# Stick-breaking values and forget gates as one token-major product of 264 columns, pooled features inside the forgetting attention

## The chip, the cores and the metric

One core of one Trainium2 chip runs the whole kernel. The metric is device microseconds of one execution; the kernel before takes 1484.4 us (median of 3 runs, 1484.27 to 1484.52). Five engines work side by side, each on its own in-order queue: TensorE (PE; its weight loads are shown as PEld), VectorE (DVE), ScalarE (ACT), GpSimd (POOL) and SyncE (SP, here only DMA issues).

## The reference, cut to what matters

Two layers over 512 tokens of width 1024. The change is in the first one, which makes eleven slices of one projection, runs three mixers on them, and adds the result to the residual stream.

```python
IN_SPLITS = (FOX_W, FOX_W, FOX_W, FOX_W,   # fq fk fv fg: 512 each
             FOX_HEADS,                    # ff: 8 forget gates
             POOL_W, POOL_W,               # px pg: 256 each
             SB_W, SB_W, SB_W, SB_W)       # sq sk sv sg: 256 each

def hybrid_layer(x, ...):
    h = rms_norm(x, norm_g)
    proj = jnp.einsum('bsd,de->bse', h, w_in)
    (fq, fk, fv, fg, ff, px, pg, sq, sk, sv, sg) = jnp.split(proj, idx, axis=-1)
    fq = rms_norm(to_heads(fq, FOX_HEADS), q_norm_g)
    fk = rms_norm(to_heads(fk, FOX_HEADS), k_norm_g)
    log_f = jax.nn.log_sigmoid((ff + b_f).astype(jnp.float32)).transpose(0, 2, 1)
    # logit[t,s] = q.k/sqrt(D) + c[t] - c[s], c = cumsum(log_f), s <= t, softmax over s
    fox_out = from_heads(forgetting_attention(fq, fk, fv, log_f)) * jax.nn.silu(fg)
    # (trailing mean over 2, 4, 8, 16 tokens minus px) @ w_pool, scaled
    pool_out = multiscale_pool(px, w_pool, pool_scale) * jax.nn.silu(pg)
    # A[t,s] = sigmoid(z_ts) * prod_{s<j<t} (1 - sigmoid(z_tj)), s < t
    sb_out = from_heads(stick_breaking_attention(sq, sk, sv)) * jax.nn.silu(sg)
    return x + concat([fox_out, pool_out, sb_out]) @ w_out
```

The second block (matrix memory, sliding-window attention, two MLPs with per-layer embeddings) is untouched.

## The kernel before

Activations lie transposed, features on the 128 partitions and 512 tokens along a row. Every fp32 product is made of three matmuls on parts in reduced fp32: high by high, high activation by low weight, low activation by high weight (`A_hi`, `A_lo`, `W_hi`, `W_lo`). Weights come in 238 blocks of 128 x 1024 from one stream, in the order in which `lay_out` puts them: SP fetches a block, POOL splits it into high and low (L534, L536) into one of four slots, PE uses it, and the slot is free again when PE has counted the block in `block_done`.

A feature-major tile is 128 output features for all tokens: one block, 8 depth steps of three matmuls with 512 moving columns, into one of four banks of PSUM (`product`, L644 to L646). A token-major product (`value_product`, L669 to L671) has activations as the stationary operand and weights as the moving one, and gives values with tokens on partitions, as the attentions need them.

The order is written out by hand, per engine, and kept together by semaphores; `PHASES` counts the blocks and reads of each phase. Around the change it is:

- `raw_product`: phase `qk1`, 8 tiles of queries and keys on un-normed input. DVE scales each by the norm (`scaled_qk`, L1831) while it also makes `A_lo` (L1742).
- phase `sbfg1`: 11 feature-major tiles in the order ff, sq, sq, sk, sk, px, px, fg x4. The ff tile has 8 useful columns of weights; the other 120 are zeros. ACT evicts each tile. After tiles 1, 3, 5 and 7 PE adds two head norms each (`head_norm`, L807 and L808: the mean of squares of one 128-row tile of q or k). For each of the 8 tiles, ACT then takes a square root (`head_sd`, L1303), DVE a reciprocal (L1866) and a product (L1869), which raises `qk_normed`.
- `pe.wait_ge(qk_normed, 8)`, then phase `v1`: the forgetting attention's values, token-major, 96 matmuls of 512 columns into banks 4 to 7. Banks 4 and 5 are those that the head norms use.
- Beside `v1`, ACT and DVE turn ff into a running sum in three bf16 parts (`fox_gates`), and ACT's queue issues six small DMAs that spread them over the rows of `NEG_C`. PE waits for those (`fox_gates_in`) ahead of the attention.
- `forgetting_attention`: 12 steps; inside stand two feature-major tiles of phase `late1` (`late_tile`, L975 to L977), sv's two tiles. ACT evicts them to `SQ` (`late_value`).
- `stick_breaking`: PE turns sv's tiles (`turn_late_values`, L985, two groups of four 128 x 128 transposes), DVE copies them to `V1` (`store_late_values`, L1878), and four more late tiles (sg, pg) stand between its steps. DVE averages px (`pool`) ahead of its own part.

The wait on which a good deal turns stands between two products:

```python
from_a("sbfg1", "norm", lambda i: [head_norm(i), head_norm(i + 1)] if i in (0, 2, 4, 6) else None)
pe.wait_ge(qk_normed, 8)
value_product("v1", v1_summed)
pe.wait_ge(fox_gates_in, 96)
```

`product` calls `beside(i - 1)` behind tile `i`, so the pair for `i` stands behind tile `i + 1`.

Of the kernel before, what the change touches and what calls it, by code (L numbers as in the profile page):

```python
# [19 lines left out]
F32 = mybir.dt.float32  # L20
# [7 lines left out]
P = 128  # L28
T = 512
# [147 lines left out]
def build(nc, x, weights, constants, params, positions, ple_in, out):  # L177
    with ExitStack() as ctx:
# [6 lines left out]
        def sem(name):  # L185
            return ctx.enter_context(nc.semaphore(name))
# [27 lines left out]
        with ExitStack() as part:  # L214
            QK = sb("QK", [P, 8, T], F32, part)

            SBQ, SBK = sb("SBQ", [P, 2, T], F32, part), sb("SBK", [P, 2, T], F32, part)
            PX = sb("PX", [P, 2, PAD + T], F32, part)
            with ExitStack() as sub:
                SQ_hi, SQ_lo = sb("SQ_hi", [P, 2, T], F32R, sub), sb("SQ_lo", [P, 2, T], F32R, sub)  # L220
            V1 = sb("V1", [P, NT, 6, P], F32, part)
            with ExitStack() as sub:
                R_hi, R_lo = sb("R_hi", [P, KD, T], F32R, sub), sb("R_lo", [P, KD, T], F32R, sub)
                RSTD = sb("RSTD", [P, T], F32, sub)
            G1 = sb("G1", [P, 8, T], F32, part)
            WIN, POOLED = sb("WIN", [P, 2, PAD + T], F32, part), MIX
            with ExitStack() as sub:
                NEG_C = sb("NEG_C", [P, FOX_HEADS, T], BF16, sub)
                with ExitStack() as prelude:
                    FF = sb("FF", [FOX_HEADS, 3, T], F32, prelude)  # L230
                    FF_PART = sb("FF_PART", [FOX_HEADS, 3, T], BF16, prelude)

                PR, PT = sb("PR", [P, 2, T], F32, sub), sb("PT", [P, 4, T], F32, sub)
                SHARE, TO_TURN = sb("SHARE", [P, T], F32, sub), sb("TO_TURN", [P, T], F32, sub)
                MINUS_R = sb("MINUS_R", [P, 2, P], F32R, sub)
            with ExitStack() as sub:
                ATT = sb("ATT", [P, 2, PACKED], F32, sub)
            with ExitStack() as sub:
                SP_lo = sb("SP_lo", [P, 2, PACKED], F32R, sub)
                SP_hi = sb("SP_hi", [P, 2, PACKED], F32R, sub)  # L240
            with ExitStack() as sub:
                ANG, TURN = sb("ANG", [P, T], F32, sub), sb("TURN", [P, T], F32, sub)
                ROT_TMP = sb("ROT_TMP", [P, T], F32, sub)
# [67 lines left out]
        act_own, dve_own = sem("act_own"), sem("dve_own")  # L311
        turned = sem("turned")
        v1_summed, v2a_summed, v2b_summed = sem("v1_summed"), sem("v2a_summed"), sem("v2b_summed")
        v3_summed = sem("v3_summed")
        v_ready = sem("v_ready")

# [235 lines left out]
        def _(pe):  # L552
# [105 lines left out]
            def value_product(phase, finished):  # L658
# [22 lines left out]
                for t in range(NT):  # L681
                    for k in (2 * b, 2 * b + 1):
                        done = multiply(b, t, k)
                    done.then_inc(block_done if t == NT - 1 else finished, 1)

            def window_values(between):

# [292 lines left out]

            def turn_late_values(i):

                pe.wait_ge(by_act, PLAN["late1"].before + 1 + i)
                for t in range(NT):
                    mm = pe.transpose(PS[:, 6 + i, t * P:t * P + P], SQ[:, i, t * P:t * P + P], const("ident"))  # L985
                mm.then_inc(turned, 1)

            def stick_breaking():
# [46 lines left out]

                late = PLAN["late1"].before
                turn_late_values(0)
                scores(0)
                turn_late_values(1)
                pe.wait_ge(minus_in, 1)  # L1040
                pe.wait_ge(v_ready, 1)
                late_tile(2, 6)
                pe.wait_ge(v_ready, 2)
                late_tile(3, 7)
# [185 lines left out]
        def _(act):  # L1230
# [60 lines left out]

            def take_fox_gates(bank):
                act.activation(FF[:, 0, :], bank[0:FOX_HEADS], ACT.Identity, bias=param("b_f", 0, slice(0, FOX_HEADS))).then_inc(by_act, 1)

            def fox_gates():
                act.wait_ge(by_act, PLAN["sbfg1"].act_before + 1)
                log_one_plus_exp(FF[:, 1, :], FF[:, 0, :]).then_inc(fox_soft, 1)

# [12 lines left out]

            def gates_sb_pool(i, bank, at):
                if not isinstance(i, int) or i >= 7:
                    act.activation(G1[:, i - 7, :], bank, ACT.Copy).then_inc(by_act, 1)
                elif i == 0:
                    take_fox_gates(bank)
                else:
                    sb_pool(i - 1, bank, at)
# [9 lines left out]
            def sb_pool(i, bank, at):  # L1328
                if i < 2:
                    act.activation(SBQ[:, i, :], bank, ACT.Copy, scale=QK_SCALE).then_inc(by_act, 1)  # L1330
                elif i < 4:
                    act.activation(SBK[:, i - 2, :], bank, ACT.Copy).then_inc(by_act, 1)
                else:
                    act.activation(PX[:, i - 4, PAD:], bank, ACT.Copy).then_inc(by_act, 1)

# [28 lines left out]
            def forgetting_attention():  # L1364
# [19 lines left out]
                for g in range(FOX.steps):  # L1384
                    exponent(g, 0)
                    exponent(g, 1)
                    if g == 0:
                        late_value(0)
# [49 lines left out]
            def stick_breaking():  # L1438
# [33 lines left out]

                late_value(1)
                softplus_pair(0)
# [25 lines left out]

            def late_value(i):

                ph = PLAN["late1"]
                act.wait_ge(qk_ms, 8)
                act.wait_ge(block_done, ph.first + i + 1)
                act.activation(SQ[:, i, :], PS[:, (SPREAD_BANK, 2)[i], :], ACT.Copy).then_inc(by_act, 1)

# [164 lines left out]
            for n in (0, 1):  # L1672
                head_squares(n)
            sums("sbfg1", gates_sb_pool)
            act.wait_ge(by_act, PLAN["v1"].before)
# [61 lines left out]
        def _(dve):  # L1737
# [62 lines left out]
            def first_norm():  # L1800
# [25 lines left out]
                low_part(KD - 1, 0, MIX[:, (KD - 1) % 2, :])  # L1826
                scaled_qk(KD - 1)

            def scaled_qk(i):
# [185 lines left out]
            def pool(c):  # L2015

                if c == 0:
                    dve.wait_ge(by_act, PLAN["sbfg1"].act_before + 7)
                    own(dve.memset(WIN[:, :, 0:PAD], 0.0))
# [325 lines left out]
            forgetting_attention()  # L2345
            store_late_values()
            pool(0)
# [47 lines left out]
def lay_out(a):  # L2395
# [36 lines left out]
    def col(v, at=0):  # L2432
        c = np.zeros((P, 1), np.float32)
        c[at:at + v.size, 0] = v
        return c

    b_gates = col(a["a_b_igate_2"][0])
# [6 lines left out]
    parts = {  # L2444
        "norm_g": _columns(a["norm_g"]), "b_f": col(a["b_f"][0]),
        "q_norm_g": np.concatenate([a["q_norm_g"][0]] * 2)[:, None],
# [36 lines left out]
```

## Time and profile before

| | |
|---|---|
| runs | 1484.27, 1484.40, 1484.52 us |
| profiled execution, span from first to last instruction | 1484.1 us |
| median less span | 0.3 us |
| PE busy, matmuls | 1475.0 us (99%), 7150 |
| DVE, ACT, POOL busy | 708.6 (48%), 435.8 (29%), 902.7 us (61%) |
| mean granted clock of TensorE | 0.999 of full speed |
| stretches of the first layer (us from the span's start) | qk1 to 56.7, sbfg1 to 120.3, v1 to 142.1, forgetting attention to 191.7, stick-breaking to 238 |

The page lists one time for the profiled execution, its span. A matmul's record is longer than the distance to the next one, since matmuls overlap in the array; what one costs in a row of many is the distance from start to start. A row such as `x4` merges neighbours of one kind.

### The profile page before, as it was taken

To read this page: it belongs to the slowest core of one execution; us is meant where nothing else is said; L and a number is where in the kernel's file an instruction comes from. 1 tells how busy PE (TensorE), PEld (TensorE's weight loads), DVE (VectorE), ACT (ScalarE), POOL (GpSimd) and SP (SyncE) were. 2 spreads that over 40 slices of the span, in tenths; PEclk is the share of its full clock that TensorE was granted. 3 is DMA by queue.
4 is the path that set the end of the run, shared out by engine and by line. 5 is a ranking of instruction groups with operands and counts; after the bars stand their busy time and mean duration, and the time that the engine had idled before them with its cause. 6 is when DMAs were issued, how large, how long until landed. Compare 5 with 4: busy or idle time off the path is not lost.

```text
span 1484.1 us, 19739 instructions
## 1 busy us (share of the span) xinstructions
PE 1475.0 (99%) x7150; PEld 1199.4 (81%) x7150; DVE 708.6 (48%) x863; ACT 435.8 (29%) x884; POOL 902.7 (61%) x719
## 2 busy tenths in 40 slices
PE   9999999999999999999999999999999999999999
PEld 7888677888888888888888888867888888888887
DVE  5674658350046676003541284877777300552253
ACT  3242665141123422001210053766152100221032
POOL 7766035486633597666776656810659666777653
PEclk9999999999999999999999999999999999999999
DMA  6323011233311233332333322400323333233322
GB/s 208 110 89 101 22 44 57 85 100 99 99 58 56 86 108 105 99 99 89 96 99 99 99 71 86 128 30 15 100 72 113 100 99 98 89 97 99 99 85 86
DMA packets 37315, 132.72 MB, mean 89 GB/s; under 512 B 4304, under 2 KB 4736, under 8 KB 37248
## 3 DMA queue, kind: packets, MB, share of 16 engines
q1 hardware_dynamic: 36576, 129.52, 28.2%
q10 hardware_dynamic: 672, 2.23, 0.4%
q8 instruction: 51, 0.84, 0.2%
q14 instruction: 16, 0.13, 0.0%
HBM read 129.59 MB, written 2.10 MB: 89 GB/s over the span
## 4 chain that ended last, share of the span: by engine, by line
PE 97%; ACT 2%; DVE 1%; DMA 0%; issue 0%; SPq 0%; ACTq 0%
PE PS L644 22%; PE PS L645 22%; PE PS L646 22%; PE PS L595 3%; PE PS L596 3%; PE PS L577 3%; PE PS L826 2%; PE PS L669 1%; PE PS L670 1%; PE PS L671 1%; PE PS L1105 1%; PE PS L918 1%; PE PS L933 1%; PE PS L790 1%; PE PS L788 1%; PE PS L789 1%
## 5 line engine op out<-in xcount | busy, mean ns | idle before, releaser
L536 POOL TENSOR_TENSOR W_lo<-W_raw,W_hi 128x1024 fp32r<-128x1024 f32 x238 | 600.5, 2523 | 19.9
L533 POOL TENSOR_TENSOR HOLD<-HOLD 1x1 f32<-1x1 f32 x238 | 63.5, 267 | 544.9 <-PE PS L646 302.4
L644 PE MATMUL PS<-A_hi,W_hi 128*128 128x512 f32 x904 | 352.3, 390 | 0.1
L646 PE MATMUL PS<-A_lo,W_hi 128*128 128x512 f32 x904 | 351.8, 389 | 0.0
L645 PE MATMUL PS<-A_hi,W_lo 128*128 128x512 f32 x904 | 351.7, 389 | 0.0
L534 POOL TENSOR_SCALAR W_hi<-W_raw 128x1024 fp32r<-128x1024 f32 x238 | 247.4, 1040 | 0.0
L644 PEld LDWEIGHTS PS<-A_hi,W_hi 128*128 128x128 f32 x904 | 169.7, 188 | 36.9 <-issue 0.8
L644 PE MATMUL PS<-H_hi,W_hi 128*128 128x512 f32 x512 | 199.2, 389 | 0.0
L645 PE MATMUL PS<-H_hi,W_lo 128*128 128x512 f32 x512 | 199.2, 389 | 0.0
L646 PE MATMUL PS<-H_lo,W_hi 128*128 128x512 f32 x512 | 199.2, 389 | 0.0
L646 PEld LDWEIGHTS PS<-A_lo,W_hi 128*128 128x128 f32 x904 | 169.7, 188 | 35.3
L645 PEld LDWEIGHTS PS<-A_hi,W_lo 128*128 128x128 f32 x904 | 169.7, 188 | 34.9
L2186 DVE TENSOR_TENSOR H_lo<-SQR,H_hi 128x512 f32 (+1 forms) x64 | 122.1, 1908 | 57.9 <-ACT H_hi L1619 57.9
L1616 ACT ACTIVATE RELU<-PS 128x512 f32<-128x512 f32 x64 | 38.0, 594 | 308.3 <-PE PS L646 300.2
L2184 DVE TENSOR_TENSOR SQR<-RELU 128x512 f32<-128x512 f32 x64 | 81.5, 1273 | 80.0 <-ACT RELU L1616 80.0
L644 PEld LDWEIGHTS PS<-H_hi,W_hi 128*128 128x128 f32 x512 | 96.1, 188 | 20.1
L646 PEld LDWEIGHTS PS<-H_lo,W_hi 128*128 128x128 f32 x512 | 96.1, 188 | 19.9
L645 PEld LDWEIGHTS PS<-H_hi,W_lo 128*128 128x128 f32 x512 | 96.1, 188 | 19.8
L2123 DVE TENSOR_TENSOR X<-X,PS 128x512 f32<-128x512 f32 x32 | 21.9, 688 | 170.7 <-PE PS L646 170.6
L2120 DVE SCALAR_TENSOR_TENSOR X<-X,PS 128x512 f32<-128x512 f32 x24 | 16.4, 688 | 173.7 <-PE PS L646 167.7
L1579 ACT ACTIVATE SQ<-X 128x512 f32<-128x512 f32 x28 | 17.8, 636 | 198.5 <-DVE X L2123 176.2
L595 PE MATMUL PS<-A_hi,W_hi 128*128 128x512 f32 x141 | 56.0, 397 | 1.0 <-ACT A_hi L1599 1.0
(346 smaller groups left out, 2045.7 us busy)
## 6 DMA issues: line engine op xcount, KB each, us to landing
W_raw<-in_weights SPq DMA_DIRECT2D x238, 512.0 KB, 3.5
X<-in_x SPq DMA_DIRECT2D x4, 512.0 KB, 7.3
out<-X SPq DMA_DIRECT2D x7, 256.0 KB, 4.2
RELU<-in_ple_in ACTq DMA_DIRECT2D x2, 512.0 KB, 3.6
CONST<-in_constants ACTq DMA_DIRECT2D x1, 849.5 KB, 6.5
PARAM<-in_params SPq DMA_DIRECT2D x1, 320.5 KB, 8.8
SIN<-in_positions ACTq DMA_DIRECT2D x1, 256.0 KB, 3.8
out<-X SPq DMA_DIRECT2D x2, 128.0 KB, 1.7
```

The source lines that it names most:

```text
L533: pool.tensor_tensor(HOLD[:, 1 + s:2 + s], HOLD[:, 0:1], HOLD[:, 0:1], ALU.add)
L534: pool.tensor_scalar(W_hi[:, s, :], W_raw[:, r, :], 1.0, 1.0, ALU.mult, ALU.mult).then_inc(w_hi, 1)
L536: pool.tensor_tensor(W_lo[:, s, :], W_raw[:, r, :], W_hi[:, s, :].bitcast(F32), ALU.subtract).then_inc(w_lo, 1)
L577: done = pe.matmul(PS[:, i, :], W_hi[:, slot, k * P:k * P + P], moving, start=False, stop=k == KD - 1)
L595: pe.matmul(PS[:, i, :], W_hi[:, slot, w], moving, start=k == 0, stop=False)
L596: pe.matmul(PS[:, i, :], W_lo[:, slot, w], moving, start=False, stop=False)
L644: pe.matmul(PS[:, bank, :], W_hi[:, slot, w], hi[:, kk, :], start=first, stop=False)
L645: pe.matmul(PS[:, bank, :], W_lo[:, slot, w], hi[:, kk, :], start=False, stop=False)
L646: done = pe.matmul(PS[:, bank, :], W_hi[:, slot, w], lo[:, kk, :], start=False, stop=last)
L1616: act.activation(RELU[:, slot, :], bank, ACT.Relu).then_inc(by_act, 1)
L2184: dve.tensor_tensor(SQR[:, slot, :], RELU[:, slot, :], RELU[:, slot, :], ALU.mult).then_inc(h_sq, 1)
L2186: dve.tensor_tensor(H_lo[:, i, :], SQR[:, slot, :], H_hi[:, i, :].bitcast(F32), ALU.subtract).then_inc(h_lo, 1)
```

## The change

sv and ff become one token-major product ahead of `sbfg1`: a new phase `sbv1` of three blocks, of which each holds three depth steps of 264 moving columns (256 of sv, 8 of ff; the third block has two). Its 96 matmuls (3 parts x 8 depth steps x 4 token tiles) use banks 0 to 3. ACT evicts sv straight into `V1` and the 8 gate columns into `FFT`, which DVE clears first. One transpose on PE turns `FFT` back to gates by tokens, and ACT takes it into `FF` in four small instructions (`take_fox_gates`). `sbfg1` falls from 11 tiles to 8 (sq, sq, sk, sk, fg x4), with the head norms behind the same tile numbers as before. px's two tiles take the place of sv's inside the forgetting attention (`late_pool`). The eight transposes of sv and DVE's two copies go away. There are still 238 weight blocks.

```diff
-PHASES = [("qk1", 8, 1, "dve"), ("sbfg1", 11, 1, "act"), ("v1", 4, 1, "act"),
+PHASES = [("qk1", 8, 1, "dve"), ("sbv1", 4, 0.75, "act"), ("sbfg1", 8, 1, "act"), ("v1", 4, 1, "act"),
           ("late1", 6, 1, "act"), ("out1", 8, 1, "dve"),
...
+            def values_and_gates():
+                ph, stage_at = PLAN["sbv1"], KD * A_STAGE["norm"]
+                def multiply(k, t):
+                    slot, tokens = (ph.first + k // SBV_TILES) % W_SLOTS, slice(t * P, t * P + P)
+                    w = slice(k % SBV_TILES * SBV_WIDTH, (k % SBV_TILES + 1) * SBV_WIDTH)
+                    bank = VALUE_BANKS["sbv1"][t]
+                    if k == 0:
+                        reader, count = ph.bank_read[bank]
+                        pe.wait_ge(sums_read[reader], count)
+                    out = PS[:, bank, 0:SBV_WIDTH]
+                    pe.matmul(out, A_hi[:, k, tokens], W_hi[:, slot, w], start=k == 0, stop=False)
+                    pe.matmul(out, A_hi[:, k, tokens], W_lo[:, slot, w], start=False, stop=False)
+                    return pe.matmul(out, A_lo[:, k, tokens], W_hi[:, slot, w], start=False, stop=k == KD - 1)
...
+            def turn_fox_gates():
+                pe.wait_ge(by_act, PLAN["sbv1"].before + NT)
+                pe.transpose(PS[:, GATE_BANK, 0:P], FFT[:].rearrange("p t c -> p (t c)"), const("ident")).then_inc(ff_turned, 1)
...
-            def turn_late_values(i):
-                pe.wait_ge(by_act, PLAN["late1"].before + 1 + i)
-                for t in range(NT):
-                    mm = pe.transpose(PS[:, 6 + i, t * P:t * P + P], SQ[:, i, t * P:t * P + P], const("ident"))
-                mm.then_inc(turned, 1)
...
             raw_product()
-            from_a("sbfg1", "norm", lambda i: [head_norm(i), head_norm(i + 1)] if i in (0, 2, 4, 6) else None)
+            values_and_gates()
+
+            def beside_gates(i):
+                if i == 0:
+                    turn_fox_gates()
+                if i == 1:
+                    pe.wait_ge(ff_taken, NT)
+                if i in (0, 2, 4, 6):
+                    head_norm(i)
+                    head_norm(i + 1)
+
+            from_a("sbfg1", "norm", beside_gates)
             pe.wait_ge(qk_normed, 8)
             value_product("v1", v1_summed)
...
+            def values_and_gates():
+                ph = PLAN["sbv1"]
+                act.wait_ge(ff_zeroed, 1)
+                for t in range(NT):
...
+                    act.activation(V1[:, t, NT:NT + 2, :], PS[:, bank, 0:2 * P].rearrange("p (g c) -> p g c", g=2), ACT.Copy)
+                    act.activation(FFT[:, t, 0:FOX_HEADS], PS[:, bank, 2 * P:SBV_WIDTH], ACT.Copy).then_inc(by_act, 1)
+
+            def take_fox_gates():
+                act.wait_ge(ff_turned, 1)
+                for t in range(NT):
+                    rows = slice(t * P // NT, t * P // NT + FOX_HEADS)
+                    act.activation(FF[:, 0, t * P:t * P + P], PS[rows, GATE_BANK, 0:P], ACT.Identity,
+                                   bias=param("b_f", 0, rows)).then_inc(ff_taken, 1)
...
-            def store_late_values():
-                for i in range(2):
-                    dve.wait_ge(turned, i + 1)
-                    dve.tensor_copy(V1[:, :, NT + i, :],
-                                    PS[:, 6 + i, :].rearrange("p (t f) -> p t f", t=NT)).then_inc(v_ready, 1)
...
-    stream = [_blocks(w) for w in (fq, fk, ff, sq, sk, px, fg)] + [_token_blocks(fv)]
-    stream += [_blocks(w) for w in (sv, sg, pg, a["w_out"][0], gates2, wm[:, 0:1024])]
+    stream = [_blocks(w) for w in (fq, fk)] + [values]
+    stream += [_blocks(w) for w in (sq, sk, fg)] + [_token_blocks(fv)]
+    stream += [_blocks(w) for w in (px, sg, pg, a["w_out"][0], gates2, wm[:, 0:1024])]
```

Two places of the order on PE. The first is the end of `sbfg1`, where the last pair of head norms (L807 and L808 before, L844 and L845 now) and the first matmul of `v1` (L669 before, L670 now) stand. Before:

```order
L646 MATMUL PS<-A_lo,W_hi 128x512
L807 MATMUL PS<-SQ_hi,HEAD_MEAN_R 128x512 [waits qk_normed,qk_lo]
L808 MATMUL PS<-SQ_lo,HEAD_MEAN_R 128x512
L807 MATMUL PS<-SQ_hi,HEAD_MEAN_R 128x512 [waits qk_normed,qk_lo]
L808 MATMUL PS<-SQ_lo,HEAD_MEAN_R 128x512
L644 MATMUL PS<-A_hi,W_hi 128x512 [waits w_lo,sums_read_act]
...
L669 MATMUL PS<-W_hi,A_hi 128x512 [waits w_lo,qk_normed]
```

The three dots are three whole tiles, 72 matmuls with the one shown. Now, at the same place:

```order
L647 MATMUL PS<-A_lo,W_hi 128x512
L844 MATMUL PS<-SQ_hi,HEAD_MEAN_R 128x512 [waits qk_normed,qk_lo]
L845 MATMUL PS<-SQ_lo,HEAD_MEAN_R 128x512
L844 MATMUL PS<-SQ_hi,HEAD_MEAN_R 128x512 [waits qk_normed,qk_lo]
L845 MATMUL PS<-SQ_lo,HEAD_MEAN_R 128x512
L670 MATMUL PS<-W_hi,A_hi 128x512 [waits w_lo,qk_normed]
L671 MATMUL PS<-W_lo,A_hi 128x512
```

The first matmul of `v1`, with the same wait, stands right behind the last head norm.

The second is the start of the new product, behind the last matmul of `raw_product` (L827); `sums_read_dve` is what DVE raises when it has scaled a tile of queries or keys and so freed its bank. Now:

```order
L827 MATMUL PS<-R_hi,W_lo 128x512
L699 MATMUL PS<-W_hi,A_hi 128x264 [waits sums_read_dve,w_lo,a_lo]
L700 MATMUL PS<-W_lo,A_hi 128x264
L701 MATMUL PS<-W_hi,A_lo 128x264
L699 MATMUL PS<-W_hi,A_hi 128x264 [waits sums_read_dve]
```

Four token tiles take four banks within the first depth step, so the fourth group of three waits for the last of the eight tiles that DVE scales; before, the fourth bank was first needed three tiles later.

## Rows read from the trace of the kernel before

**Rows 1.** The page: busy time of the engines, and the chain that ended last

```profile
PE 1475.0 (99%) x7150; PEld 1199.4 (81%) x7150; DVE 708.6 (48%) x863; ACT 435.8 (29%) x884; POOL 902.7 (61%) x719
...
PE 97%; ACT 2%; DVE 1%; DMA 0%; issue 0%; SPq 0%; ACTq 0%
```

**Rows 2.** Waits of PE: for whom, us in total, times, longest

```profile
PE PS L762 <- ACT R_hi L1280: 1.9, 1, 1.9
PE PS L744 <- DVE MEAN L1745: 1.5, 1, 1.5
PE PS L595 <- ACT A_hi L1599: 1.0, 4, 0.2
```

**Rows 3.** Timeline of PE, first and last of v1's 96: start us, us, what

```profile
120.30 0.39 PE L669 MATMUL PS<-W_hi,A_hi 128*128 128x512 f32 x1
...
141.83 0.39 PE L671 MATMUL PS<-W_hi,A_lo 128*128 128x512 f32 x1
```

**Rows 4.** Timeline of PE, second and last of 48 matmuls with 256 moving columns

```profile
958.86 0.28 PE L696 MATMUL PS<-W_lo,B_hi 128*128 128x256 f32 x1
...
964.37 0.28 PE L697 MATMUL PS<-W_hi,B_lo 128*128 128x256 f32 x1
```

**Rows 5.** Timeline of PE, two neighbours with 384 moving columns

```profile
206.39 0.33 PE L1009 MATMUL PS<-SP_hi,MINUS_R 128*128 128x384 f32 x1
206.56 0.34 PE L1012 MATMUL PS<-SP_hi,MINUS_R 128*128 128x384 f32 x1
```

**Rows 6.** Timeline of PE, the two groups of transposes and what follows each

```profile
191.66 0.60 PE L985 MATMUL PS<-CONST,SQ 128*128 128x128 f32 x4
192.19 2.43 PE L997 MATMUL PS<-SBQ,SBK 64*128 64x512 f32 x16
...
195.01 0.61 PE L985 MATMUL PS<-CONST,SQ 128*128 128x128 f32 x4
195.37 0.48 PE L975 MATMUL PS<-A_hi,W_hi 128*128 128x512 f32 x1
```

**Rows 7.** Timeline of PE, the last head norm and the matmul behind it

```profile
103.74 0.40 PE L808 MATMUL PS<-SQ_lo,HEAD_MEAN_R 128*128 128x512 f32 x1
103.97 0.39 PE L644 MATMUL PS<-A_hi,W_hi 128*128 128x512 f32 x1
```

**Rows 8.** Timeline of DVE, from the seventh reciprocal to the eighth product

```profile
104.43 3.36 DVE L1866 RECIPROCAL PS<-MIX 128x512 f32<-128x512 f32 x1 [2.41 <-ACT MIX L1303]
107.83 0.75 DVE L1869 SCALAR_TENSOR_TENSOR QK<-QK,PARAM,PS 128x512 f32<-128x512 f32 x1
108.50 3.35 DVE L1866 RECIPROCAL PS<-MIX 128x512 f32<-128x512 f32 x1
111.88 0.75 DVE L1869 SCALAR_TENSOR_TENSOR QK<-QK,PARAM,PS 128x512 f32<-128x512 f32 x1
```

**Rows 9.** Stretches of PE at the start: busy us (count), granted clock, DMA share, GB/s

```profile
7.00:8.00 1.00, 0.00 (x0) 1.00 0.96 340
8.00:9.00 1.00, 0.33 (x1) 1.00 1.01 381
...
10.00:11.00 1.00, 1.00 (x3) 0.50 1.02 410
...
12.50:13.00 0.50, 0.50 (x3) 0.98 1.04 419
```

**Rows 10.** Timeline of PE at the start: two matmuls there, idle before in brackets

```profile
8.68 1.94 PE L762 MATMUL PS<-R_hi,W_hi 128*128 128x512 f32 x3 [1.85 <-ACT R_hi L1280]
...
11.26 0.63 PE L749 MATMUL PS<-R_hi,W_lo 128*128 128x512 f32 x1
11.69 0.63 PE L762 MATMUL PS<-R_hi,W_hi 128*128 128x512 f32 x1
```

**Rows 11.** Timelines of PE, DVE and POOL where the new product will start

```profile
56.73 0.39 PE L644 MATMUL PS<-A_hi,W_hi 128*128 128x512 f32 x1
...
56.93 0.69 DVE L1831 TENSOR_TENSOR QK<-PS,RSTD 128x512 f32<-128x512 f32 x1 [0.23 <-PE PS L790]
...
52.66 2.90 POOL L536 TENSOR_TENSOR W_lo<-W_raw,W_hi 128x1024 fp32r<-128x1024 f32 x1
```

**Rows 12.** Timelines of ACT and PE: after the first pair of head norms; 128 columns

```profile
71.53 0.59 ACT L1330 ACTIVATE SBQ<-PS 128x512 f32<-128x512 f32 x1
...
74.00 0.39 PE L644 MATMUL PS<-A_hi,W_hi 128*128 128x512 f32 x1
...
146.00 0.37 ACT L1372 ACTIVATE PR<-PS,SMALL 128x128 f32<-128x128 f32 x1 [1.64 <-DVE SMALL L1905]
```

**Rows 13.** Timeline of ACT's queue: the six DMAs of the gates

```profile
125.76 4.52 ACTq L1683 DMA_DIRECT2D NEG_C<-FF_PART  x6
```

More of the change, by code:

```diff
@@ L57 @@
 PACKED = 2 * T + 2 * P
+SBV_TILES, SBV_WIDTH, GATE_BANK = 3, 2 * P + 8, 3
 OUT1_ORDER = (0, 1, 2, 3, 6, 7, 4, 5)
@@ L229, in build @@
                 with ExitStack() as prelude:
+                    FFT = sb("FFT", [P, NT, P // NT], F32, prelude)
                     FF = sb("FF", [FOX_HEADS, 3, T], F32, prelude)
@@ L311, in build @@
         act_own, dve_own = sem("act_own"), sem("dve_own")
-        turned = sem("turned")
+        sbv_summed, ff_zeroed, ff_turned, ff_taken = (sem(n) for n in ("sbv_summed", "ff_zeroed", "ff_turned", "ff_taken"))
         v1_summed, v2a_summed, v2b_summed = sem("v1_summed"), sem("v2a_summed"), sem("v2b_summed")
         v3_summed = sem("v3_summed")
-        v_ready = sem("v_ready")
         zeroed, hold_set = sem("zeroed"), sem("hold_set")
@@ L684, in value_product @@
                     done.then_inc(block_done if t == NT - 1 else finished, 1)
+            def values_and_gates():
[11 more added lines that the diff above has]
+                    return pe.matmul(out, A_lo[:, k, tokens], W_hi[:, slot, w], start=False, stop=k == KD - 1)
+                for k in range(KD):
+                    pe.wait_ge(a_lo, stage_at + k + 1)
+                    if k % SBV_TILES == 0:
+                        pe.wait_ge(w_lo, ph.first + k // SBV_TILES + 1)
+                    if k // SBV_TILES == KD // SBV_TILES:
+                        continue
+                    for t in range(NT):
+                        done = multiply(k, t)
+                    if k % SBV_TILES == SBV_TILES - 1:
+                        done.then_inc(block_done, 1)
+                for t in range(NT):
+                    for k in range(KD // SBV_TILES * SBV_TILES, KD):
+                        done = multiply(k, t)
+                    done.then_inc(block_done if t == NT - 1 else sbv_summed, 1)
+            def turn_fox_gates():
+                pe.wait_ge(by_act, PLAN["sbv1"].before + NT)
+                pe.transpose(PS[:, GATE_BANK, 0:P], FFT[:].rearrange("p t c -> p (t c)"), const("ident")).then_inc(ff_turned, 1)
             def window_values(between):
@@ L1290, in first_norm @@
                     split(MIX[:, k % 2, :], k, 0, mix_ready, k + 1)
-            def take_fox_gates(bank):
-                act.activation(FF[:, 0, :], bank[0:FOX_HEADS], ACT.Identity, bias=param("b_f", 0, slice(0, FOX_HEADS))).then_inc(by_act, 1)
+            def values_and_gates():
+                ph = PLAN["sbv1"]
+                act.wait_ge(ff_zeroed, 1)
+                for t in range(NT):
+                    if t < NT - 1:
+                        act.wait_ge(sbv_summed, t + 1)
+                    else:
+                        act.wait_ge(block_done, ph.last)
+                    bank = VALUE_BANKS["sbv1"][t]
+                    act.activation(V1[:, t, NT:NT + 2, :], PS[:, bank, 0:2 * P].rearrange("p (g c) -> p g c", g=2), ACT.Copy)
+                    act.activation(FFT[:, t, 0:FOX_HEADS], PS[:, bank, 2 * P:SBV_WIDTH], ACT.Copy).then_inc(by_act, 1)
+            def take_fox_gates():
+                act.wait_ge(ff_turned, 1)
+                for t in range(NT):
+                    rows = slice(t * P // NT, t * P // NT + FOX_HEADS)
+                    act.activation(FF[:, 0, t * P:t * P + P], PS[rows, GATE_BANK, 0:P], ACT.Identity,
+                                   bias=param("b_f", 0, rows)).then_inc(ff_taken, 1)
             def fox_gates():
-                act.wait_ge(by_act, PLAN["sbfg1"].act_before + 1)
+                act.wait_ge(ff_taken, NT)
                 log_one_plus_exp(FF[:, 1, :], FF[:, 0, :]).then_inc(fox_soft, 1)
@@ L1310, in head_squares, with gates_sb @@
                 act.activation(PS[:, 6 + i % 2, :], QK[:, i, :], ACT.Square).then_inc(qk_sq, 1)
[L1312 to L1316, printed above, removed]
-                else:
-                    sb_pool(i - 1, bank, at)
+            def gates_sb(i, bank, at):
+                if i >= 4:
+                    act.activation(G1[:, i - 4, :], bank, ACT.Copy).then_inc(by_act, 1)
+                elif i < 2:
+                    act.activation(SBQ[:, i, :], bank, ACT.Copy, scale=QK_SCALE).then_inc(by_act, 1)
+                else:
+                    act.activation(SBK[:, i - 2, :], bank, ACT.Copy).then_inc(by_act, 1)
+                if i == 1:
+                    take_fox_gates()
                 if i in (0, 2, 4, 6):
@@ L1326, in gates_sb_pool @@
                     fox_gates()
[L1328 to L1334, printed above, removed]
             def token_values(phase, finished, dst):
@@ L1673, in _ @@
                 head_squares(n)
-            sums("sbfg1", gates_sb_pool)
+            values_and_gates()
+            sums("sbfg1", gates_sb)
             act.wait_ge(by_act, PLAN["v1"].before)
@@ L1827, in first_norm @@
                 scaled_qk(KD - 1)
+                dve.memset(FFT[:], 0.0).then_inc(ff_zeroed, 1)
             def scaled_qk(i):
@@ L2015, in pool @@
             def pool(c):
+                dve.wait_ge(by_act, PLAN["late1"].before + c + 1)
                 if c == 0:
-                    dve.wait_ge(by_act, PLAN["sbfg1"].act_before + 7)
                     own(dve.memset(WIN[:, :, 0:PAD], 0.0))
@@ L2345, in _ @@
             forgetting_attention()
-            store_late_values()
             pool(0)
@@ L2435, in col @@
         return c
+    b_f = sum(col(a["b_f"][0], t * P // NT) for t in range(NT))
     b_gates = col(a["a_b_igate_2"][0])
```

25 lines of the change are left out of this document (12 added, 13 removed).

## The prediction

> **What bounds the kernel now.** I read the page first: PE is busy for 1475.0 of 1484.1 us, no other engine above 61%, and the chain that ended last is 97% PE [rows 1]. Then the waits of PE: the longest is 1.9 us and stands at the start, and the rest together is a few us [rows 2]. So PE is never starved behind the first 10 us: what the change takes from PE's queue is gained in full, and any wait that it adds is paid in full, since nothing later has slack to give it back. The question is therefore two sums on one engine, columns and waits. The timelines give both. A stream of 512-column matmuls starts one every (141.83 - 120.30) / 95 = 0.2266 us [rows 3], one of 256 columns every (964.37 - 958.86) / 46 = 0.1198 us [rows 4].
>
> **Columns taken away.** `sbfg1` loses three tiles (ff and the two of px), and px takes sv's places inside the forgetting attention, one tile for one. Net, 3 x 24 = 72 matmuls of 512 columns go: 72 x 0.2266 = 16.3 us.
>
> **Columns added.** 96 matmuls of 264 columns. No row has 264; between the two streams above each further column costs (0.2266 - 0.1198) / 256 = 0.0004 us, so one takes 0.1198 + 8 x 0.0004 = 0.123 us, and 96 take 11.8 us. From below, 0.1198 each is 11.5 us; from above, two neighbours of 384 columns start 0.17 us apart [rows 5], 16.3 us in all. I take 0.123, since 264 is 8 columns from one row and 120 from the other. The columns give 16.3 - 11.8 = 4.5 us.
>
> **Transposes.** The two groups of four go: from the start of each to the start of what follows it is 0.53 and 0.36 us [rows 6], 0.9 us together. One transpose of the gates is added: a quarter of such a group is 0.13, the whole of the shorter one 0.36; I take 0.2. Gain 0.7 us. PE's work thus shrinks by 5.2 us. If that were all, the time would be 1479.2.
>
> **The start of the new product.** Its fourth group of matmuls waits for the last scaling by DVE, which ended at 56.93 + 0.69 = 57.62; PE began what followed `raw_product` at 56.73 and needs 9 x 0.123 = 1.1 us for the three groups ahead, until 57.84 [rows 11]. The cover is 0.2 us: cost nothing, 0.3 at most. The last split that POOL had finished by then ended at 52.66 + 2.90 = 55.56 [rows 11]; it is the third block behind `qk1`, since slots are filled four blocks ahead, so the weights of all three new blocks lie ready. The number of blocks, and so of SP's DMAs, is unchanged. ACT's eight new evictions stand where it waited for PE, and DVE's clearing of `FFT` where it waited for ACT.
>
> **The gates on their way.** PE waits for `ff_taken` ahead of tile 3. In the trace ACT started the eviction that stands ahead of the four new instructions at 71.53 and PE the tile after next at 74.00 [rows 12]. The eviction takes 0.59 and the four, at no more than the 0.37 of a 128-column instruction [rows 12], 1.5: done at 73.6. Cost nothing, with 0.4 us to spare; without that cover, tenths.
>
> **The wait that loses its cover.** This decides. PE may start `v1` only when all eight `qk_normed` are in. The last pair of head norms still stands behind tile 7; before, three more tiles followed, now `v1` does. In the trace the last head norm gave way to the next matmul at 103.97 [rows 7]. From there the chain went ACT square root, DVE reciprocal at 104.43, product, reciprocal, product, ended at 111.88 + 0.75 = 112.63 [rows 8]. Three tiles hid it: `v1` began at 120.30 [rows 3], 7.7 us after the chain had ended. Without them PE stands from 103.97 to 112.63, with the signal some 8.7 us, and with nothing in its queue that may pass. Neither ACT nor DVE gets less to do in that chain, and the pairs keep their distance of two tiles, so it is no shorter. From both sides: one reciprocal that someone else spared would take off 3.4, and I see none; nothing on ACT or DVE stands newly in it.
>
> **TensorE's clock behind the wait.** At the start of this trace PE stood idle for 1.85 us, up to 8.68 [rows 10], and the granted clock fell to 0.50, the 1.2 GHz level, with the first matmuls, and was back at 0.98 and more only in the stretch from 12.50 [rows 9]. Matmuls of 512 columns started 0.43 us apart in it [rows 10]. The new gap is four to five times as long, in front of `v1`'s dense matmuls. From 8.68 to 12.50 is 3.8 us, in which PE does the work of half that time: 1.9 us lost if it all falls behind the gap; nothing lost if the level holds; if the low stretch were a third longer, 2.5. I take 1.8, by the row.
>
> The Trainium skill (TensorE: Matmul & The Clock Gate, "Why this matters for your kernels") warns against idle gaps of TensorE between bursts of matmuls, since its clock falls in them, and so speaks against this change as it is laid out. By that rule the 1.8 us belong in the sum; without it, and if the low stretch at the start belonged to the start alone, the sum would end 1.8 us earlier. The trace agrees, by the one gap that it has (a granted clock of 0.50 behind 1.85 us).
>
> **Sum.** -4.5 (columns) -0.7 (transposes) +8.7 (wait) +1.8 (clock) = +5.3 us on the profiled execution's 1484.1. The median of the runs is 0.3 above it, 1484.4, and I add to that: **1489.7 us**.
>
> **What is late next.** The gates' DMAs. ACT's queue issued them until 125.76 + 4.52 = 130.28 [rows 13], by a chain on DVE that begins behind the eighth product and so moves with the wait. `v1` now ends at 112.7 + 96 x 0.2266 = 134.4 on the same scale, later still with the low clock. They have 4 us to land: no cost. Px in sv's places is evicted by the same kind of instruction, and DVE, rid of two copies, begins its averages earlier; PE waits for them nowhere in the trace.
>
> **The rivals.**
>
> *The clock holds.* The wait is there, but the level stays at 2.4 GHz or is back at once: 1484.4 + 3.5 = 1487.9. Against it stands the one gap in the trace, much shorter, behind which it fell [rows 9, 10].
>
> *The wait is hidden after all, and the time falls.* The mechanism would be the chain behind the last head norm: if it took under 5.2 us instead of 8.7, the columns would win; that is, if one of the two reciprocals (3.36 and 3.35) fell away or ran beside the other. Gone altogether, the time is 1479.2. For it speaks only that POOL will have little to do in the new gap, so that DVE is nearly alone; against it that the two reciprocals are 6.7 us of DVE's own work [rows 8], and that PE's order has nothing to put between.
>
> *264 columns cost more than their share.* At the 384-column spacing the columns give nothing [rows 5], and the sum is 1489.7 + 4.5 = 1494.2. Against it: in the stream of 256 no matmul starts late [rows 4]. A smaller form, in which the covers of 0.2 and 0.4 us above give way, adds under 1 us.
>
> *The change doesn't do what it says.* PE's order shows 96 matmuls of 264 and eight tiles, so this is left at nothing.
>
> **How the numbers follow.** The forecast (wait and low clock) has 0.79; the clock holds 0.10; the 264 columns cost more or a small cover gives way by over 1 us 0.06; the chain is hidden 0.05. What this kernel's measurement can tell from no change is about 0.2%, 3.0 us: slower means above 1487.4, faster below 1481.4. Slower takes the forecast, the dear columns and nine tenths of "the clock holds", which lies only 0.5 above the bound: 0.94. Within 0.2% falls the rest of that case and half of a shortened chain: 0.03. Faster: 0.03. The range: the forecast's own ends are a wait of 8.5 to 8.9, columns and transposes of 4.8 to 5.5 and a clock of 1.0 to 2.5, which at the far ends are 1484.4 + 8.5 - 5.5 + 1.0 = 1488.4 and 1484.4 + 8.9 - 4.8 + 2.5 = 1491.0; it is drawn down to 1487.7 to take in the clock that holds.
>
> **What would show it.** Right: in the timeline of PE an idle of 8 to 9 us ahead of the first matmul of `v1`, released by DVE's product on `QK`; behind it a granted clock of 0.5 for about 3 us; the new matmuls 0.123 us apart; the gap from `raw_product` to the first tile 11.8 us; no other new wait of PE above 0.5 us. Wrong: `v1` beginning within a microsecond or two of the last head norm, which would make it faster; new matmuls 0.17 apart; or a wait of PE for the gates' DMAs or for `ff_taken`.

## The result, and the profile after

The changed kernel takes 1490.38 us (median of 6 runs, 1489.81 to 1490.66), the kernel before 1485.53 (6 runs, 1484.27 to 1487.18): a ratio of 1.0035, with a 95% interval of 1.0025 to 1.0044. In a second set of runs, on one chip, it was 1491.62 against 1484.59, a ratio of 1.0043 (1.0029 to 1.0057). The change makes the kernel slower, by some 5 us in the first set and 7 in the second; most of what lies between the two comes from the start of the execution, as stands below.

The page of the changed kernel answers to [rows 1]. From it, the busy time of the engines, two lines of the 40 slices, and the chain that ended last:

```profile
PE 1471.3 (99%) x7167; PEld 1197.4 (80%) x7167; DVE 704.3 (47%) x862; ACT 436.8 (29%) x893; POOL 901.4 (61%) x719
...
PE   9997999999999999999999999999999999999999
...
PEclk9998999999999999999999999999999999999999
...
PE 95%; ACT 2%; DVE 1%; POOL 1%; DMA 1%; issue 0%; SPq 0%; ACTq 0%
```

PE is busy for 3.7 us less than before, yet the span is 3.5 us longer (1487.6 against 1484.1). One slice, the fourth, is not full, and the clock sags in the same slice. The waits of PE (engine, tile and line that waited, who released it: total, times, longest), which answer to [rows 2], say what stands there:

```profile
PE PS L670 <- DVE QK L1918: 8.6, 1, 8.6
...
PE PS L799 <- ACT R_hi L1317: 0.4, 1, 0.4
PE PS L825 <- POOL W_lo L537: 0.2, 1, 0.2
```

The first line is new: the first matmul of `v1` waits 8.6 us for DVE's product on `QK`, the last head norm. No other wait is new, but for 0.2 us at L825 in the first product. PE's timeline from the last head norm on (start, duration, engine, line; in brackets the idle time ahead and what ended it), to be read against [rows 7] and [rows 3]:

```profile
113.74 0.39 PE L845 MATMUL PS<-SQ_lo,HEAD_MEAN_R 128*128 128x512 f32 x1
122.69 0.80 PE L670 MATMUL PS<-W_hi,A_hi 128*128 128x512 f32 x1 [8.56 <-DVE QK L1918]
123.28 0.63 PE L671 MATMUL PS<-W_lo,A_hi 128*128 128x512 f32 x1
123.71 0.63 PE L672 MATMUL PS<-W_hi,A_lo 128*128 128x512 f32 x1
```

Nothing of `sbfg1` is left behind the last head norm, and the first matmuls of `v1` start 0.43 us apart, not 0.23. DVE's timeline in the same stretch shows that the chain itself did not change; the last three rows are of the gates' chain that follows on DVE:

```profile
114.44 3.36 DVE L1915 RECIPROCAL PS<-MIX 128x512 f32<-128x512 f32 x1 [2.41 <-ACT MIX L1357]
117.83 0.75 DVE L1918 SCALAR_TENSOR_TENSOR QK<-QK,PARAM,PS 128x512 f32<-128x512 f32 x1
118.50 3.35 DVE L1915 RECIPROCAL PS<-MIX 128x512 f32<-128x512 f32 x1
121.89 0.75 DVE L1918 SCALAR_TENSOR_TENSOR QK<-QK,PARAM,PS 128x512 f32<-128x512 f32 x1
123.01 1.76 DVE L1888 MEMSET NEG_C<- 128x2048 uint32 x1 [0.38 <-issue]
...
128.65 0.68 DVE L1901 TENSOR_TENSOR FF<-FF,FF_PART 8x512 f32<-8x512 f32 x1
129.36 0.41 DVE L1898 CAST FF_PART<-FF 8x512 bf16<-8x512 f32 x1
```

The four rows of the head norms have the durations of [rows 8] to the hundredth. And the stretches (busy time of PE, PEld, DVE, ACT and POOL, granted clock, DMA share, GB/s):

```profile
116.00:117.00 1.00, 0.00 (x0) 0.00 (x0) 1.00 (x1) 1.00 (x1) 0.92 (x1) 0.84 0.00 0
117.00:122.00 5.00, 0.00 (x0) 0.00 (x0) 4.93 (x4) 4.93 (x6) 0.00 (x0) 0.50 0.36 105
122.00:124.00 2.00, 1.31 (x3) 1.12 (x4) 1.62 (x2) 1.06 (x1) 0.00 (x0) 0.50 0.00 0
...
126.00:127.00 1.00, 1.00 (x4) 0.81 (x3) 0.96 (x2) 0.00 (x0) 0.00 (x0) 0.54 0.00 0
127.00:130.00 3.00, 3.00 (x14) 2.44 (x14) 2.61 (x6) 0.00 (x0) 0.00 (x0) 1.00 0.00 0
```

The granted clock falls to 0.50, the 1.2 GHz level, while PE stands idle, and stays there until 127, some 4 us behind PE's first matmul. From its first matmul to its last `L670`, `v1` takes 122.7 to 145.9, 23.2 us, against 120.3 to 141.4, 21.1 us, before.

**The start of the execution** moves these comparisons, and has to be taken out. In the profile of before PE stood idle for 1.85 us at the start, and the clock fell [rows 9, 10]; in the profile of after it is 0.38 us, and the clock did not fall. So the two profiles differ by 1.78 us before the change has had any say: PE begins what follows `raw_product` at 54.95, not 56.73. Counted from there, the span of after is 1487.6 - 54.95 = 1432.65 us and that of before 1484.1 - 56.73 = 1427.37: 5.3 us apart. Below, "with the starts taken out" means spans counted like this. The runs scatter by as much: those of before lie at 1484.3 to 1484.5 and at 1486.6 to 1487.2. In every execution with both on record the time is 2.1 or 2.2 us above the span (1489.81 over 1487.6), so the profiled execution of before, of which only the span is known, took about 1486.3, not 1484.4 (worked out, not on record). The profiled execution of the change, with the shorter start, is 1489.8 - 1484.4 = 5.4 us above the lower group of before. In the second set the profiled execution of the change had the longer start, with 2.3 us of idle time at L799, and took 1491.6, as did three of the other four within 0.4; the fifth took 1489.9, 5.3 above before's median there. I take that one for a shorter start by its time; of each set only one execution has a profile. What decides the start was not tried.

### The profile page after: what moved, and what is told of

Its sections match the earlier page's. It is cut to its first block, busy times and chain, and to the rows that moved or that the text cites. A ratio compares the mean times of both kernels' runs of the same rounds, so it can differ in the third digit from the quotient of the medians.

```text
span 1487.6 us, 19780 instructions
## 1 busy us (share of the span) xinstructions
PE 1471.3 (99%) x7167; PEld 1197.4 (80%) x7167; DVE 704.3 (47%) x862; ACT 436.8 (29%) x893; POOL 901.4 (61%) x719
## 4 chain that ended last, share of the span: by engine, by line
PE 95%; ACT 2%; DVE 1%; POOL 1%; DMA 1%; issue 0%; SPq 0%; ACTq 0%
PE PS L645 22%; PE PS L646 22%; PE PS L647 22%; PE PS L596 3%; PE PS L597 3%; PE PS L578 3%; PE PS L863 2%; PE PS L670 2%; PE PS L672 2%; PE PS L671 2%; PE PS L1131 1%; PE PS L955 1%; PE PS L970 1%; PE PS L825 1%; PE PS L827 1%; PE PS L826 1%
## 5 line engine op out<-in xcount | busy, mean ns | idle before, releaser
L645 PE MATMUL PS<-A_hi,W_hi 128*128 128x512 f32 x880 | 343.0, 390 | 0.1
L647 PE MATMUL PS<-A_lo,W_hi 128*128 128x512 f32 x880 | 342.4, 389 | 0.0
L646 PE MATMUL PS<-A_hi,W_lo 128*128 128x512 f32 x880 | 342.4, 389 | 0.0
L645 PEld LDWEIGHTS PS<-A_hi,W_hi 128*128 128x128 f32 x880 | 165.2, 188 | 35.9 <-DVE A_lo L1790 0.8
L647 PEld LDWEIGHTS PS<-A_lo,W_hi 128*128 128x128 f32 x880 | 165.2, 188 | 34.2
L646 PEld LDWEIGHTS PS<-A_hi,W_lo 128*128 128x128 f32 x880 | 165.2, 188 | 34.1
L2166 DVE TENSOR_TENSOR X<-X,PS 128x512 f32<-128x512 f32 x32 | 21.9, 687 | 170.8 <-PE PS L647 170.7
L596 PE MATMUL PS<-A_hi,W_hi 128*128 128x512 f32 x141 | 56.0, 397 | 1.0 <-ACT A_hi L1646 1.0
```

The lines of the kernel that those rows point to most:

```text
L596: pe.matmul(PS[:, i, :], W_hi[:, slot, w], moving, start=k == 0, stop=False)
L645: pe.matmul(PS[:, bank, :], W_hi[:, slot, w], hi[:, kk, :], start=first, stop=False)
L646: pe.matmul(PS[:, bank, :], W_lo[:, slot, w], hi[:, kk, :], start=False, stop=False)
L647: done = pe.matmul(PS[:, bank, :], W_hi[:, slot, w], lo[:, kk, :], start=False, stop=last)
```

## Experiments

**The change once more**, on one chip with the next three.

> The changed kernel again, beside the kernel before on the same chip. Theory (wait and clock): PE idles 8.6 us ahead of v1, v1 takes 24.0 us instead of 21.8, the columns and transposes give 5.2 to 5.6: 5.0 to 5.4 us slower than before in spans counted from the first matmul of the new product's place (56.7 before). Rival (the chip's state at the start makes the difference): the idle stands, but the two kernels' times differ by under 2 us once they run side by side.

Measured: the 1491.62 us of the second set (5 runs), with the same 8.6 us at L670. PE's first matmul of the new product, in the profile of after and in this one:

```profile
54.95 0.28 PE L699 MATMUL PS<-W_hi,A_hi 128*128 128x264 f32 x1
...
56.90 0.28 PE L699 MATMUL PS<-W_hi,A_hi 128*128 128x264 f32 x1
```

With the starts taken out it is 1489.5 - 56.90 = 1432.60 us, the changed kernel's number to within 0.1 and 5.2 above before, as expected; the rival falls, since side by side the two kernels' times differ by 7.0. This run serves as the mark for the next three. In the five runs that follow, PE begins at this place at 55.16, 55.20, 57.42, 55.26 and 55.40.

**The gap filled.** To price the clock by itself, PE does 34 matmuls that nobody reads while it waits:

```
 from_a("sbfg1", "norm", beside_gates)
+pe.wait_ge(by_act, PLAN["sbfg1"].before + 5)
+for n in range(34):
+    pe.matmul(PS[:, 0, :], HEAD_MEAN_R[:], A_hi[:, n % KD, :], start=True, stop=True)
 pe.wait_ge(qk_normed, 8)
```

> 34 matmuls of 512 columns into an unused bank fill 7.7 us of the gap ahead of v1; their result is read by nobody. Theory: the granted clock stays at 1.0 through v1, whose 96 matmuls take 21.8 us; the wait itself stays (v1 begins as late as before); 2.1 us faster than the changed kernel. Rival (the low clock is free, since v1's end is followed by a wait for the gates' DMAs or for ACT): v1 is shorter and the attention begins no earlier; no faster than the changed kernel by more than 0.5 us.

Measured: 1488.16 us (11 runs, 1487.69 to 1490.1), ratio to before 1.0025 (1.0016 to 1.0034). PE's timeline at the end of the gap, and the two stretches that answer to the low ones above:

```profile
120.71 1.57 PE L1229 MATMUL PS<-A_hi,HEAD_MEAN_R 128*128 128x512 f32 x6
122.91 0.50 PE L670 MATMUL PS<-W_hi,A_hi 128*128 128x512 f32 x1 [0.63 <-DVE QK L1921]
```

```profile
117.00:122.00 5.00, 5.00 (x23) 3.92 (x21) 4.96 (x3) 4.93 (x6) 0.20 (x1) 1.00 0.36 105
122.00:127.00 5.00, 4.37 (x20) 3.42 (x19) 4.52 (x6) 1.29 (x1) 0.00 (x0) 1.00 0.01 3
```

`v1` still begins when DVE lets it, 8.9 us behind the start of the last head norm, as in the changed kernel (122.69 - 113.74), but the clock stays at 1.00, and `v1` takes 21.2 us again. Between executions of like start that is worth 1489.9 - 1488.0 = 1.9 us, and with the starts taken out 1432.6 - 1430.7 = 1.9 as well (2.1 were expected). The rival (a low clock that costs nothing) falls: the attention begins 2.0 us earlier too. The wait and the clock are two prices, and the larger one is the wait.

**The head norms one pair earlier.** The first pair moves into the new product, behind its third depth step, the others one pair up, so that the last stands behind tile 5 and two tiles follow:

```
+if k == SBV_TILES - 1:
+    head_norm(0)
+    head_norm(1)
...
-if i in (0, 2, 4, 6):
-    head_norm(i)
-    head_norm(i + 1)
+if i in (0, 2, 4):
+    head_norm(i + 2)
+    head_norm(i + 3)
```

ACT's square roots and squares move with them.

> The four pairs of head norms each stand one pair earlier: the first inside the new product, the last behind tile 5, so two tiles (10.9 us) stand between it and v1; the logarithm of the gates follows at tile 5. Nothing is added or taken away on any engine. Theory: no idle above 0.5 us ahead of v1, clock 1.0, 10.7 us faster than the changed kernel and 5.2 to 5.6 faster than before. Rival (the 264 columns or the new chain of the gates cost the time): v1 begins without a gap, yet the kernel stays within 3 us of the changed kernel.

Measured: **1479.15 us** (6 runs, 1479.1 to 1481.49), ratio to before 0.9966 (0.9954 to 0.9978). This version beats both kernels. PE's timeline from `sbfg1` into `v1`:

```profile
114.03 0.39 PE L647 MATMUL PS<-A_lo,W_hi 128*128 128x512 f32 x1
114.26 0.39 PE L670 MATMUL PS<-W_hi,A_hi 128*128 128x512 f32 x1
```

The distance is 0.23 us, that of a full stream. DVE's last product ended at 111.28 + 0.75 = 112.03, 2.2 us ahead of `v1`. With the starts taken out this kernel is 10.9 us faster than the changed kernel, where 10.7 were expected. So the rival falls: the new product and px inside the attention cost nothing, and their gain of 5.4 us had been there all along, under a loss of twice its size.

**Other banks for `v1`.** The wait ahead of `v1` exists because `v1` sums into banks that the head norms use. Here it takes the banks of the new product, and only the attention waits for the norms:

```
-VALUE_BANKS = {..., "v1": (4, 5, 6, 7), ...}
+VALUE_BANKS = {..., "v1": (0, 2, 3, 1), ...}
...
-pe.wait_ge(qk_normed, 8)
 value_product("v1", v1_summed)
 pe.wait_ge(fox_gates_in, 96)
 pe.wait_ge(qk_normed, 8)
-pe.wait_ge(by_act, PLAN["v1"].before)
+pe.wait_ge(by_act, PLAN["v1"].before + 3)
```

> v1 goes to banks 0, 2, 3, 1, which the head norms don't use, and so doesn't wait for them; PE waits for them behind v1. Theory: the gap ahead of v1 is gone, but the gates' chain (DVE behind the last head norm, then six DMAs) is late next: it lands 22 to 28 us behind the last head norm, v1 ends 21.8 us behind it, so PE waits 0.5 to 6 us ahead of the attention; 5 to 10 us faster than the changed kernel. Rival (the gates have slack, as they had before): no wait behind v1 and the full 10.7 us.

Measured: 1489.29 us (8 runs, 1488.02 to 1490.64), ratio to before 1.0029 (1.0018 to 1.0039). The wait moved. PE's first matmul of the attention:

```profile
145.00 1.66 PE L879 MATMUL PS<-QK 64*128 64x128 f32 x8 [6.29 <-ACT V L1392]
```

PE had summed the last of `v1` by 145.00 - 6.29 = 138.71. ACT, which it waits for, could not evict the four banks ahead of its own DMA issues:

```profile
138.22 4.52 ACTq L1730 DMA_DIRECT2D NEG_C<-FF_PART  x6
142.78 0.45 ACTq L1731 DMA_DIRECT2D SIN<-in_positions  x1
143.28 2.06 ACT L1392 ACTIVATE V<-PS 128x512 f32<-128x512 f32 x4 [17.73 <-issue]
```

Those wait for the gates' chain on DVE, which ran beside POOL's splits of `v1`'s next blocks. DVE's rows, and POOL's:

```profile
130.33 2.50 DVE L1897 CAST FF_PART<-FF 8x512 bf16<-8x512 f32 x1
...
134.92 2.76 DVE L1900 TENSOR_TENSOR FF<-FF,FF_PART 8x512 f32<-8x512 f32 x1
137.72 0.41 DVE L1897 CAST FF_PART<-FF 8x512 bf16<-8x512 f32 x1
```

```profile
130.10 2.45 POOL L537 TENSOR_TENSOR W_lo<-W_raw,W_hi 128x1024 fp32r<-128x1024 f32 x1
...
134.69 2.45 POOL L537 TENSOR_TENSOR W_lo<-W_raw,W_hi 128x1024 fp32r<-128x1024 f32 x1
```

The same CAST takes 0.41 or 2.50 us, the same subtraction 0.68 or 2.76, and each long one ends within 0.6 us of the POOL instruction that began ahead of it. In the changed kernel the chain, from the clearing of `NEG_C` to the last CAST, ran where POOL did nothing (from 117 to 130.6), and took 123.01 to 129.77, 6.8 us; here it takes 125.48 to 138.13, 12.7 us. This misses the theory's 5 to 10 us: the kernel is 2.3 us faster than the changed one in the medians, and 1.6 with the starts taken out (1488.5 - 57.42 = 1431.1 against 1432.65). The new wait of 6.3 us is near the forecast of 0.5 to 6, and the attention does begin 4.1 us earlier (145.00 - 57.42 against 146.67 - 54.95). But the theory put nothing for the clock behind the new wait, and there the first stretch of the attention runs at 0.50. The changed kernel's first matmul of the attention, and that stretch here:

```profile
146.67 0.93 PE L879 MATMUL PS<-QK 64*128 64x128 f32 x8
```

```profile
145.00:149.00 4.00, 4.00 (x22) 2.31 (x22) 1.19 (x3) 1.95 (x4) 0.00 (x0) 0.50 0.39 124
```

So a `v1` that starts 8.7 us earlier buys 1.6 us: taking away the wait ahead of one product is not enough where the chain behind it feeds the next stage too. The head norms have to be done earlier, as in the kernel above.

**The kernel before, with late head norms.** The reverse test, on another chip with the next one: no new product, only the pairs three tiles later.

```
-lambda i: [head_norm(i), head_norm(i + 1)] if i in (0, 2, 4, 6) else None
+lambda i: [head_norm(i - 3), head_norm(i - 2)] if i in (3, 5, 7, 9) else None
```

> The kernel before, in which the four pairs of head norms stand three tiles later (behind tiles 3, 5, 7 and 9 of sbfg1's eleven, where they stood behind 0, 2, 4 and 6), so that one tile is left between the last pair and v1, as in the change; nothing else is touched. Theory (the change loses by the wait for the head norms and the clock behind it, whatever product put it there): PE stands some 8.6 us ahead of v1 behind DVE's last product on QK, the granted clock is about 0.5 in that wait and 2 to 4 us behind it, v1 takes about 24 us from its first matmul to the attention's, where it took 21.9, and the time is before's 1484.6 + 8.6 + 2.1 = 1495.3 us (1494 to 1497 with the start's differences). Rival (the loss comes from the new product or from px inside the attention): no wait above 3 us, and the time within 3 us of before.

(The expectation counts one tile too many between the last pair and `v1`; there is none, here and in the change.) Measured: 1495.87 us (5 runs, 1494.86 to 1496.04) against 1484.56, ratio 1.0075 (1.0061 to 1.0089). PE at the start of `v1`, and the clock:

```profile
127.52 0.80 PE L669 MATMUL PS<-W_hi,A_hi 128*128 128x512 f32 x1 [8.56 <-DVE QK L1869]
```

```profile
124.00:128.00 4.00, 0.48 (x1) 0.48 (x2) 3.59 (x3) 3.86 (x4) 0.00 (x0) 0.50 0.20 83
128.00:132.00 4.00, 4.00 (x14) 3.12 (x14) 3.90 (x5) 0.00 (x0) 0.00 (x0) 0.69 0.00 0
```

The same 8.56 us and a like fall of the clock, without the change: 11.3 us in the medians, 10.3 for the run whose start had little idle time (1494.86), 10.1 with the starts taken out. Up to the attention's first matmul `v1` takes 127.52 to 150.90, 23.4 us, where 24 were expected and before shows 21.9 (120.30 to 142.15): 1.5 us for the clock, which with the wait makes the 10.1. The order of PE's queue alone makes the loss.

**Px left where it was.** The new product stays; px goes back into `sbfg1` (ten tiles), and no late tile stands in the forgetting attention:

```
-("sbfg1", 8, 1, "act") ... ("late1", 6, 1, "act")
+("sbfg1", 10, 1, "act") ... ("late1", 4, 1, "act")
...
-late_tile(0, SPREAD_BANK)
...
-late_tile(1, 2, range(0, 2))
...
-late_tile(1, 2, range(2, KD))
```

> The change, in which the two tiles of px stay in sbfg1 (ten tiles) and no late tile stands in the forgetting attention: the token-major product of 264 columns alone. Theory: three tiles stand between the last pair of head norms and v1, 16.3 us against the 8.7 us of the chain, so PE does not wait there and the granted clock stays 1.0 up to the attention. The columns and the transposes give 5.2 us, as in the kernel with the head norms one pair earlier (1479.15). What two tiles (10.9 us) hid in the attention comes out as new waits of PE there: I expect 5 to 9 us in all, and 1484 to 1488 us. Rival A (the two tiles hid nothing): no new wait in the attention, 1479.3 us. Rival B (the wait ahead of v1 is not a matter of the tiles between): 8 us ahead of v1 all the same, and 1490 us or more.

(Here too one tile less: two stand between, 10.9 us.) Measured: 1486.05 us (11 runs, 1484.42 to 1488.49), ratio to before 1.0008 (0.9999 to 1.0017), so not told apart from before, and as expected. `v1` follows the last tile without a wait, at a clock of 1.00. New waits stand in the attention and behind it:

```profile
PE PS L900 <- ACT PR L1413: 3.0, 2, 2.1
...
PE PS L1018 <- DVE QK L1957: 1.5, 1, 1.5
```

```profile
150.00:152.00 2.00, 0.04 (x1) 0.04 (x1) 1.97 (x3) 1.01 (x5) 0.93 (x1) 1.00 0.00 0
152.00:156.00 4.00, 3.93 (x15) 1.61 (x16) 0.57 (x2) 2.41 (x9) 0.00 (x0) 0.57 0.40 131
```

PE waits 2.15 us for the first exponentials and the clock falls to 0.57 for 4 us, which costs about 4 x 0.43 = 1.7 us (an estimate from that stretch); with the other waits that makes 3.0 + 1.5 + 1.7 = 6.2 us. The kernel with earlier norms is 6.9 us faster in the medians and 6.6 with the starts taken out; the times here scatter by 4 us, which is not explained, and the fastest runs of the two differ by 5.3. So both rivals fall: the two tiles in the attention hid 5 to 7 us, and between head norms and `v1` they hide some 10.5, the wait of 8.6 and 1.9 for the clock. They can't stand in both places; the norms can move instead.

## Why the prediction was right

Forecast were 1489.7 us and slower; 1490.4 were measured, and the range holds it. The median of the second set, 1491.6, lies 0.6 us above the range's upper end of 1491.0. By the two profiles it is the starts that part them, and of those the sum knew nothing; that the number came as close as 0.7 us is in part luck. The mechanism does not hang on the starts. Step by step:

- **Columns.** The 96 matmuls of 264 columns run from 54.95 to 66.56, 11.6 us or 0.121 each, where 0.123 was put; PE's timeline at the end of the product:

```profile
66.32 0.28 PE L700 MATMUL PS<-W_lo,A_hi 128*128 128x264 f32 x1
66.44 0.28 PE L701 MATMUL PS<-W_hi,A_lo 128*128 128x264 f32 x1
66.56 0.40 PE L645 MATMUL PS<-A_hi,W_hi 128*128 128x512 f32 x1
```

  The rival with dear columns (0.17) falls by these rows.
- **Columns and transposes together** were put at 5.2 us. The kernel with earlier head norms, in which nothing else is changed on PE, shows 1484.59 - 1479.15 = 5.4. It is also the time that the rival "the wait is hidden after all" gave, 1479.2, reached another way: not by a shorter chain, which stayed at its 8.6, but by an earlier one.
- **Transposes.** The distance from the stick-breaking scores to the late tile behind them, which held one group [rows 6], was 195.37 - 192.19 = 3.18 us and is now 199.06 - 196.27 = 2.79; a group is worth 0.4, about what was put:

```profile
196.27 2.43 PE L1027 MATMUL PS<-SBQ,SBK 64*128 64x512 f32 x16
...
199.06 0.48 PE L1012 MATMUL PS<-A_hi,W_hi 128*128 128x512 f32 x1
```

- **The wait** was put at 8.7 us and is 8.56, with the chain's rows unchanged and from the cause named. The kernel before shows the same 8.56 once its norms stand as late.
- **The clock** was put at 1.8 us from the one gap in the trace of before. `v1` took 2.1 us longer in the profile, 1.9 less when the gap was filled, and the kernel before paid 1.5 with its norms late. "The clock holds" falls: the level was at 0.50 before `v1` began. The Trainium skill (TensorE: Matmul & The Clock Gate, "Why this matters for your kernels") names idle gaps between bursts of matmuls as what drops throughput in mid-kernel; the traces agree, by 0.50 behind the gap and 1.00 with the gap filled.
- **The small covers** held. Without a wait PE went into the new product and out of it. The four instructions that take the gates on their way ended at 81.97 + 1.50 = 83.47 (ACT's timeline; in the second row the eviction that waits for tile 2):

```profile
81.97 1.50 ACT L1346 ACTIVATE FF<-PS,PARAM 8x128 f32<-8x128 f32 x4
84.20 0.60 ACT L1372 ACTIVATE SBK<-PS 128x512 f32<-128x512 f32 x1 [0.73 <-PE PS L647]
```

  Tile 3, which needs them, began at 84.00: 0.5 us to spare, where 0.4 were forecast. ACT then stood idle for 0.73. The gates' DMAs were issued until 134.4 and PE did not wait for them: 11.7 us behind the last product (122.64), where the prediction carried over 17.7 from before (112.63 to 130.28), since the chain on DVE took 6.8 us instead of before's 12.7.
- **The base.** One step was wrong in its reason: the 0.3 us between span and median were taken for what lies outside the span. That is 2.2 us; the profiled execution of before had, by its 1486.3, a start 1.9 us longer than its median. The sum was added to the median, which did not have that start; added to the profile's own time, as the prediction says it is made against, it would have given 1486.3 + 5.3 = 1491.6. With the starts taken out, the profiles' offsets are the sum: 3.5 us in span and 1.78 at the start make 5.3.

What stays open is the start: why, to judge by the times, executions of the changed kernel had the longer one more often, while the two kernels with the gap filled and with earlier norms, which start with the same instructions, mostly had the shorter one (10 of 11 and 5 of 6). It makes some 2 us of a time (54.95 against 56.90 in the two profiles of the changed kernel).

## What to carry to other kernels

When a change shortens a phase, look up what that phase was hiding: list the chains that start near its end (here a norm on ACT and DVE, 8.6 us), and count what PE has left behind each. The loss was twice the gain, and moving the start of the chain by one pair of tiles gave all of it back. Filling the gap or moving the wait to another buffer treats the place and not the chain: the first returned 1.9 us, the second put the wait 22 us later.

## What the runs showed of the hardware

DVE's small instructions on the gates are stretched by POOL's splits, as the rows of the kernel with other banks show: 0.41 us alone and 2.50 beside POOL for one CAST, 6.8 and 12.7 us for the chain. The Trainium skill (SBUF — State Buffer, "Who interferes with whom") states that the two engines share one pair of ports as an exclusive lock, so that the loser waits for the whole instruction of the other; these rows agree, since the long CAST and the long subtraction begin 0.23 us behind the start of a split and end 0.3 and 0.5 us behind its end. This was not expected, though the trace of before already held it. A row of DVE's chain there, and the split beside it:

```profile
122.45 2.77 DVE L1852 TENSOR_TENSOR FF<-FF,FF_PART 8x512 f32<-8x512 f32 x1
```

```profile
122.22 2.46 POOL L536 TENSOR_TENSOR W_lo<-W_raw,W_hi 128x1024 fp32r<-128x1024 f32 x1
```

The chain took 12.7 us in before (113.01 to 125.67) and in the kernel with earlier norms (112.41 to 125.06), and PE waited for it in neither. The changed kernel is the exception: POOL stood idle for 13.65 us, waiting for PE to free a slot, and the chain ran 5.9 us faster. By an estimate from these rows, a chain of 12.7 us would have cost nothing there either: its DMAs would have been issued until 134.4 + 5.9 = 140.3, in the kernel with other banks the attention began 2.3 us behind the last of them (142.74, 145.00), and `v1`'s last matmul begins only at 146.35.
